# Two transformer blocks on one core: the order of transposes and probability-value products in attention, the grouping of the products, and the place of one sigmoid

### What does this kernel compute?

```python
# local attention of block one, and each branch of the sparse attention of block two
s = einsum(q, k) + mask_or_bias
p = masked_softmax(s)                 # local: with a sink in the denominator
o = einsum(p, v)                      # sparse: gate-weighted sum of three branches
...
y_ml = jax.nn.sigmoid(mo) * hm        # output gate of the mLSTM, block two
```

### What does the change do?

In `product` the loop over the two heads becomes the outer one and the loop over the key tiles the inner one. In the main loop of `attention` the product of the item before always comes before the transposes; so far that order held only for items without a fill, and the transposes came first in items with one. The sigmoid of `mo` moves from behind sparse item (2, 3, 0) to behind item (2, 0, 1) (head pair, query tile, branch).

```diff
@@ product
-                    for i, (k, w) in enumerate(tiles):
-                        for a in range(2):
-                            out = ps[64 * a:64 * a + 64, sums_bank(g), n * P:n * P + P]
+                    for a in range(2):
+                        out = ps[64 * a:64 * a + 64, sums_bank(g), n * P:n * P + P]
+                        for i, (k, w) in enumerate(tiles):
@@ attention, TensorE
                 for g in range(g0, g1):
                     if g + 3 < g1:
                         scores(g + 3)
-                    parts = fill_parts(g) if fill is not None else []
-                    for r in parts:
-                        part(r)
-                    if parts:
-                        turn(g)
+                    if fill is not None:
+                        for r in fill_parts(g):
+                            part(r)
                     if g > g0:
                         product(g - 1)
-                    if not parts:
-                        turn(g)
+                    turn(g)
                 product(g1 - 1)
@@ attention, ScalarE
-                    if items[g] == ("sparse", 2, 3, 0):
+                    if items[g] == ("sparse", 2, 0, 1):
                         act.wait_ge(block_used, used(AT["mo"] + 1))
                         fn(mo[:], mo[:], ACT.Sigmoid).then_inc(ca.sem, ca.one("mo"))
```

### What did one profiled run look like?

One profiled execution on the slowest core, in us unless ns is written; L12 is line 12 of the kernel. 1 busy time (PEld: TensorE's weight loads), 2 busy tenths in 40 slices (PEclk: granted clock), 3 DMA queues, 4 the chain that ended last, 5 costly groups with the idle time before them and its releaser, 6 DMA issues.

```text
span 2265.2 us, 27734 instructions
## 1 busy us (share of the span) xinstructions
PE 2182.1 (96%) x10894; PEld 1783.8 (79%) x10894; DVE 1155.7 (51%) x1863; ACT 738.8 (33%) x1085; POOL 0.2 (0%) x4
## 2 busy tenths in 40 slices
PE   7999999999999999999999999998989899999997
PEld 5888888788887778788888877775788788888886
DVE  7655554644325764533333566775565544333334
ACT  3321212312322662331211334565432423312122
POOL 0000000000000000000000000000000000000000
PEclk9999999999999999999999999999999998999998
DMA  8554453222222112222222224110233022222221
GB/s 352 190 187 181 184 186 112 93 94 105 98 93 74 39 57 80 88 93 93 93 103 100 95 91 163 44 38 20 75 112 112 21 73 74 93 93 93 95 99 67
DMA packets 35314, 234.99 MB, mean 104 GB/s; under 512 B 4347, under 2 KB 4603, under 8 KB 7708
## 3 DMA queue, kind: packets, MB, share of 16 engines
q1 hardware_dynamic: 31968, 227.62, 27.8%
q10 hardware_dynamic: 3260, 6.19, 0.8%
HBM read 229.07 MB, written 4.72 MB: 103 GB/s over the span
## 4 chain that ended last, share of the span: by engine, by line
PE 92%; DVE 5%; ACT 2%; issue 1%; DMA 0%; ACTq 0%; DVEq 0%
PE ps L494 91%; PE ps L729 2%; DVE w_lo L1471 1%; ACT w_hi L1052 1%; DVE x L1531 0%; DVE normed L1529 0%; DVE ada_acc L1609 0%; DVE normed L1522 0%; DVE act_lo L1511 0%; DVE act_lo L1513 0%; ACT act_hi L1052 0%; DVE act L1522 0%; ACT pt L1052 0%; ACT square L1052 0%; DMA raw<-in_weights 0%
## 5 line engine op out<-in xcount | busy, mean ns | idle before, releaser
L494 PE MATMUL ps<-act_hi,w_hi 128*128 128x512 f32 x1824 | 725.6, 398 | 16.1 <-DVE act_lo L1513 6.5
L494 PE MATMUL ps<-act_lo,w_hi 128*128 128x512 f32 x1824 | 715.8, 392 | 0.0
L494 PE MATMUL ps<-act_hi,w_lo 128*128 128x512 f32 x1824 | 715.6, 392 | 0.0
L1052 ACT ACTIVATE w_hi<-raw 128x2048 fp32r<-128x2048 f32 (+1 forms) x200 | 340.7, 1704 | 319.6 <-PE ps L494 315.8
L1471 DVE TENSOR_TENSOR w_lo<-raw,w_hi 128x2048 fp32r<-128x2048 f32 x168 | 384.6, 2290 | 93.7 <-ACT w_hi L1052 88.0
L494 PEld LDWEIGHTS ps<-act_hi,w_hi 128*128 128x128 f32 x1824 | 345.8, 190 | 97.1 <-issue 17.6
L494 PEld LDWEIGHTS ps<-act_hi,w_lo 128*128 128x128 f32 x1824 | 345.8, 190 | 73.8
L494 PEld LDWEIGHTS ps<-act_lo,w_hi 128*128 128x128 f32 x1824 | 346.4, 190 | 71.3 <-issue 1.0
L494 PE MATMUL ps<-hid_hi,w_hi 128*128 128x512 f32 x656 | 261.2, 398 | 1.7 <-DVE hid_lo L1730 1.7
L494 PE MATMUL ps<-hid_lo,w_hi 128*128 128x512 f32 x656 | 260.4, 397 | 0.0
L494 PE MATMUL ps<-hid_hi,w_lo 128*128 128x512 f32 x656 | 260.4, 397 | 0.0
(11 more groups left out here) (307 smaller groups left out, 2039.6 us busy)
## 6 DMA issues: line engine op xcount, KB each, us to landing
raw<-in_weights SPq DMA_DIRECT2D x176, 1024.0 KB, 4.9
ada_raw<-in_ada SPq DMA_DIRECT2D x30, 1024.0 KB, 4.9
ada_slot<-in_ada SPq DMA_DIRECT2D x6, 1024.0 KB, 10.7
bias_rows<-biasrow ACTq DMA_DIRECT2D x8, 320.0 KB, 6.9
x<-in_x SPq DMA_DIRECT2D x1, 2048.0 KB, 15.8
table<-bias_rows ACTq DMA_DIRECT2D x1, 2048.0 KB, 8.0
result<-x SPq DMA_DIRECT2D x8, 256.0 KB, 2.0
consts<-in_consts SPq DMA_DIRECT2D x1, 1088.5 KB, 29.2
```

The lines of the kernel that those rows point to most:

```text
L494: return nc.tensor.matmul(out, lhsT, rhs, start=start, stop=stop)
L1052: return nc.scalar.activation(out, in_, func, **kw)
```

### What were the times without the change?

| | before |
|---|---|
| time, median of 3 runs | 2266.92 us (2266.37 to 2267.04) |
| profiled execution: time | 2267.04 us |
| profiled execution: span | 2265.2 us |
| PE busy | 2182.1 us (96%) |
| DVE busy | 1155.7 us (51%) |
| ACT busy | 738.8 us (33%) |
| mean granted TensorE clock, share of full | 0.978 |

### What happened to the run time?

The edit cost 1.2% of the run time.

| | before | after |
|---|---|---|
| time, median | 2266.64 us (2264.25 to 2267.04) | 2295.43 us (2290.36 to 2296.44) |
| ratio, 95% interval | | 1.0125 [1.0107, 1.0142] |
| span of the profiled execution | 2265.2 us | 2293.9 us |
| PE busy | 2182.1 us | 2204.2 us |
| mean granted clock | 0.978 | 0.971 |

The change costs 28.8 us. From the first to the last transposes of the local attention the trace has 92.5 us before (742.92 to 835.44) and 97.5 us after (743.42 to 840.95). At the first transposes of the sparse attention the trace after is 4.9 us late, at the last ones 28.2 us. So some 5 us belong to the local attention, some 23 us to the sparse one, and next to nothing to the rest.

A forecast was written before the change was run, and what follows sets the result against it. The prediction took TensorE to set the pace in both attention stretches. It summed 6.2 us for array shape changes, 4 for copy cover and 2 for lost overlap to about 12 us, giving 2278 us, range 2268 to 2287.

The forecast's parts named there:

- That TensorE sets the pace there, so added time reaches the end: Both attention stretches: TensorE runs almost without a gap, so other engines' waits matter little and added TensorE time reaches the end.
- Changes of array shape: Fill items in local and sparse attention: four changes instead of three, about 0.10 us each, 62 items, 6.2 us added.
- Cover for the copy behind each third branch: Behind third branches, only short compressed scores cover the copy of turned probabilities: 0.3 us bare, some 13 times, 4 us.
- Lost overlap of the two heads: Longest products, grouped by half: TensorE overlaps halves that do not alternate, as in six score matmuls; 2 us lost.
- halves in series: Products grouped by half: if the halves ran strictly in series nearly to the end, about 15 us.
- The sigmoid: Sigmoid of mo among query tile 0's short items: little cover, same 2.38 us TensorE wait as before, within 1 us.

### Why the forecast had the right direction and too small a size

The changed kernel took 2295.43 us against 2266.64 us, 28.8 us more; 2278 us, 12 us more, had been forecast, with a range up to 2287 us. **The main cause:** both attention stretches keep TensorE busy nearly throughout, and the change adds TensorE time and waits in three places. With the product always ahead of the transposes and nothing else changed the kernel took 13.1 us more; with the product grouped by head alone, 5.5 us; with the sigmoid moved alone, 4.0 us. Together that is 22.6 us. The clock does not make the first two: in the profiled executions the order alone had a span 12.4 us longer than before and the grouping alone one 6.8 us longer, at the same mean granted clock of 0.978.

- **That TensorE sets the pace there, so added time reaches the end:** right. From its first to its last transposes the local attention grows from 92.5 to 97.5 us, and the profile names no wait of TensorE in it: the growth is longer pitches (times from one start to the next) between matmuls.
- **Changes of array shape, forecast 6.2 us (62 fill items at 0.10 us):** right in kind, too small. The price was taken from one border, scores to fill. With the product between fill and transposes, 0.08 us are lost between fill and product and 0.06 us more go into the transposes behind the product, and with the order alone a head pair of four local items takes 12.76 us instead of 12.17, a query tile of the sparse attention with two fill items and no added wait 8.04 us instead of 7.74: about 0.15 us for each item, 9.3 us for 62. The Trainium skill ("TensorEngine Tiling (Array Packing)", Key Properties) says that changing the tiling mode drains TensorE; the trace agrees in so far as the work at the added border starts these 0.08 and 0.06 us later.
- **Cover for the copy behind each third branch, forecast 4 us:** right. Waits of 0.35 and 0.56 us at three and four key tiles, and about 0.2 us at two (there worked out from the length of the query tile: 0.49 us more, of it 0.30 for two fill items), make 1.1 us for each of the four head pairs. Together with the shape changes that is 13 to 14 us, and the order alone measured 13.1 us.
- **Lost overlap of the two heads, forecast 2 us:** this step failed. It saw that the six score matmuls overlap although each half's three are written in a row, and carried that over to products with six and eight records of one half in a row. Those lose: 0.88 to 1.14 us at three key tiles, 1.09 to 1.58 us at four, eight products each, 8 x 0.26 + 8 x 0.49 = 6.0 us. A product that changes heads after every two key tiles (four records) took 0.88 and 1.15 us, and that kernel's time was not to be told from that of before, ratio 1.0008 [0.9998, 1.0019]. That reads as an overlap that reaches only a few records ahead. The 15 us that the forecast gave for halves in series were not reached.
- **The sigmoid, forecast as the same wait within 1 us, so at next to nothing:** this step failed too. ScalarE's block of two table loads and the sigmoid (1.28 + 1.91 + 1.28 us) cost TensorE 2.38 us of waiting at the old place. At the new one it cost 3.35 us when the sigmoid was moved alone, and 3.66 and 3.71 us in two executions of the changed kernel. Behind the new place TensorE ran at half its clock for 6 to 7 us, in all three traces with the sigmoid there; with it at the old place one trace of five had such a stretch, of 3.4 us. Moved alone, it cost 5.6 us at the new place, and 2.6 us came back at the old one; with the other two parts in place, the move took the kernel from 2287.77 to 2292.46 us, 4.7 us. The forecast priced the wait, not the clock behind it.

What stays open: the parts measured alone sum to 22.6 us, the whole measured 28.8 us in one series and 26.3 us in another, 2292.46 against 2266.18 us; in the second, grouping and order together made 21.6 us of it and the sigmoid the other 4.7. The excess over the sum is not grouping and order making each other worse at full clock: a head pair of the sparse attention takes 1.5 us more with the grouping, 2.4 us with the order and 3.9 us with both. Stretches at half the clock are a likely rest. In traces of two executions of the changed kernel the spans differ by 5.4 us; the slower one lost 2.9 us to such a stretch at the start of the sparse attention and 2.2 us to one at its end, but it was also 2.8 us behind before the sparse attention began, and some 2 us came back behind it. The span of the other is 23.3 us over that of before, close to the sum of the parts. That the medians lie above the sum for this reason fits, but was not shown, and the intervals of the parts (2.9 to 7.3, 10.4 to 17.5 and 1.4 to 5.4 us) would allow the difference.

### What carries over to other kernels?

Where two halves of the array work side by side, write their matmuls in alternation or in short runs: four records of one half in a row cost next to nothing here, six cost 0.26 us and eight 0.49 us a product. Put work of one array shape together: on a TensorE that hardly waits, one order of the same work was 13 us dearer than the other, and no wait in the profile names the some 9 us of it that lie in longer pitches between matmuls. When a long block of another engine is moved, price the wait and the clock after it: here waits of 3.35 to 3.71 us were each followed by 6 to 7 us at half the clock.

### What did the runs show of the hardware?

- By the times of its records, TensorE starts matmuls of one half of the array ahead of earlier-written ones of the other half. Six score matmuls of 512 columns, three of one row half written ahead of three of the other, take 0.90 us in the kernel before, where six in a row at 0.24 us would take 1.4 us; the first ones of both halves start before the second of either (x2 in each line is one of each half):

```profile
1512.99 0.50 PE L494 MATMUL ps<-kk_hi,nq_hi 64*128 64x512 f32 x2
1513.32 0.40 PE L494 MATMUL ps<-kk_lo,nq_hi 64*128 64x512 f32 x2
1513.56 0.40 PE L494 MATMUL ps<-kk_hi,nq_lo 64*128 64x512 f32 x2
1513.89 0.38 PE L494 MATMUL ps<-w_hi,act_hi 128*128 128x256 f32 x1
```

- Two executions of one kernel can differ by stretches at half the clock: at the start of the sparse attention one execution of the changed kernel ran at 0.51 to 0.64, the other at 1.00, and the same query tile took 10.03 us in the one and 7.11 us in the other.
